# A hybrid decoder trunk on one core: loading each weight half by two transfers of 1024 columns

**Trace summary.** The page is one execution under the profiler, slowest core; times in us unless marked ns, Lnnn a source line. Parts: engine busy times, 40 slices in busy tenths (PEclk is TensorE's granted clock), DMA queues, the critical chain, the costliest instruction groups (busy, mean ns, idle before and its releaser), DMA issues.

```text
span 1627.3 us, 21698 instructions
## 1 busy us (share of the span) xinstructions
PE 1602.9 (99%) x8042; PEld 1341.4 (82%) x8042; DVE 1324.8 (81%) x1151; ACT 1104.6 (68%) x1070; POOL 165.7 (10%) x357
## 2 busy tenths in 40 slices
PE   9999999999999999999999999999999999999996
PEld 7988888888889888888887888888888888888885
DVE  6567756554465677568999999999999999999998
ACT  5355643543444557536688888888978888887885
POOL 0044440000000344403100000000000000000000
PEclk9999999999999999999999999999999999999999
DMA  9744454555545544554899999999999999999994
GB/s 339 280 169 168 169 181 156 216 184 181 195 171 177 182 155 159 192 183 191 324 421 421 421 414 397 421 408 421 409 400 421 403 421 420 402 421 402 422 420 181
DMA packets 71806, 488.90 MB, mean 300 GB/s; under 512 B 8651, under 2 KB 11932, under 8 KB 13212
## 3 DMA queue, kind: packets, MB, share of 16 engines
q1 hardware_dynamic: 68908, 483.37, 75.4%
q10 hardware_dynamic: 2800, 4.23, 0.7%
HBM read 484.94 MB, written 2.62 MB: 300 GB/s over the span
## 4 chain that ended last, share of the span: by engine, by line
PE 67%; DVE 21%; issue 6%; DMA 3%; ACT 2%; DVEq 0%; ACTq 0%; SPq 0%
PE bank L431 15%; PE bank L433 15%; PE bank L432 15%; DVE w_lo L427 8%; PE bank L2030 4%; PE bank L2031 4%; DVE e_bias L427 3%; DMA w_raw<-expert_slabs 3%; PE bank L1808 3%; PE bank L1810 3%; PE bank L1811 3%; DVE e_uy L427 3%; DVE e_v L424 3%; DVE rows L1544 1%; PE bank L2025 1%
## 5 line engine op out<-in xcount | busy, mean ns | idle before, releaser
L427 DVE TENSOR_TENSOR w_lo<-w_raw,w_hi 128x2048 fp32r<-128x2048 f32 x288 | 655.4, 2285 | 200.9 <-ACT w_hi L418 200.2
L418 ACT ACTIVATE w_hi<-w_raw 128x2048 fp32r<-128x2048 f32 x288 | 550.0, 1919 | 360.2 <-PE bank L433 245.7
L431 PE MATMUL bank<-w_hi,hT 128*128 128x512 f32 x784 | 311.9, 398 | 2.1 <-DVE w_lo L1157 1.9
L433 PE MATMUL bank<-w_hi,hT 128*128 128x512 f32 x784 | 306.0, 390 | 0.0
L432 PE MATMUL bank<-w_lo,hT 128*128 128x512 f32 x784 | 305.4, 390 | 0.0
L433 PEld LDWEIGHTS bank<-w_hi,hT 128*128 128x128 f32 x784 | 147.1, 188 | 31.6
L431 PEld LDWEIGHTS bank<-w_hi,hT 128*128 128x128 f32 x784 | 147.4, 188 | 31.2 <-DVE hT L1146 2.7
L432 PEld LDWEIGHTS bank<-w_lo,hT 128*128 128x128 f32 x784 | 147.5, 188 | 28.5
L427 DVE TENSOR_TENSOR e_bias<-w_raw,e_q 128x2048 fp32r<-128x2048 f32 x55 | 125.5, 2283 | 4.3 <-ACT e_q L418 4.3
L427 DVE TENSOR_TENSOR e_uy<-w_raw,e_k 128x2048 fp32r<-128x2048 f32 x56 | 127.9, 2283 | 0.4 <-ACT e_k L418 0.4
L424 DVE TENSOR_TENSOR e_v<-w_raw,hT 128x2048 fp32r<-128x2048 f32 x55 | 125.6, 2283 | 0.8 <-ACT hT L415 0.7
(11 more groups left out here) (361 smaller groups left out, 2865.1 us busy)
## 6 DMA issues: line engine op xcount, KB each, us to landing
w_raw<-expert_slabs SPq DMA_DIRECT2D x334, 1024.0 KB, 8.5
w_raw<-mix_slabs SPq DMA_DIRECT2D x88, 1024.0 KB, 4.8
w_raw<-dense_slabs SPq DMA_DIRECT2D x33, 1024.0 KB, 4.9
bias_lines<-bias ACTq DMA_DIRECT2D x1, 1536.0 KB, 8.3
X<-in_x SPq DMA_DIRECT2D x2, 512.0 KB, 5.9
bias<-bias_lines SPq DMA_DIRECT2D x1, 1024.0 KB, 7.1
yT<-in_ffn_norm_g ACTq DMA_DIRECT2D x2, 512.0 KB, 5.2
v_buf<-expert_slabs SPq DMA_DIRECT2D x1, 1024.0 KB, 4.8
```

The costliest lines, as they stand in the source:

```text
L418: act.activation(hi_slot(n), raw_of(n, early), ACT.Copy).then_inc(hi_ready, 1)
L427: eng.tensor_tensor(lo_slot(n), raw_of(n, early), hi_slot(n), ALU.subtract).then_inc(lo_ready, 1)
L431: pe.matmul(dst, hi, whi, start=first, stop=False, skip_group_check=True)
L433: return pe.matmul(dst, lo, whi, start=False, stop=last, skip_group_check=True)
```

**Old kernel.**

- median of 3 runs: 1627.81 us
- the profiled execution's own time: 1629.09 us
- its span, first to last instruction: 1627.3 us
- TensorE matmul busy: 1602.9 us, 99%
- VectorE busy: 1324.8 us, 81%
- ScalarE busy: 1104.6 us, 68%
- DMA, SyncE's queue (q1): 68,908 packets, 483.37 MB, 75.4% of 16 engines
- loads of halves into `w_raw`: 455: 88 mixer, 33 dense, 334 expert

**Task.**

```python
for l in range(2):
    h = rmsnorm(x, mix_norm_g[l])
    z = h @ w_in[l]                      # 1024 x 8192
    q, k, v, ch, cb, cc, ga, gc = split(z)
    a = diff_attention(q, k, v, ...)     # 8 heads, two softmax maps each
    c = cb * conv3(cc * ch)              # causal, width 3
    merged = sigmoid(ga) * (a @ w_o_attn[l]) + sigmoid(gc) * (c @ w_o_conv[l])
    x = x + merged @ w_o[l]
    h = rmsnorm(x, ffn_norm_g[l])
    if l == 0: f = swiglu(h, dense_w_gate_up, dense_w_down)        # 2816 wide
    else:      f = top-2-of-8 expert swiglu(h, ...)                # 3584 wide, 8 experts
    x = x + f
return rmsnorm(x, final_norm_g)
```

**Modification.** A load of a half is issued as two transfers, one of columns 0 to 1023 and one of columns 1024 to 2047, each of 128 partitions by 4 KB. Both add 16 to the same semaphore, and the three places that count it count 32 in place of 16. A half is taken as landed when both have landed. The two early loads are issued whole as before; only the number that stands in for them is doubled.

```diff
         def load_half(sp, n, src, cyc=0, slot_free=False):
             if n >= RAW and not slot_free:
                 sp.wait_ge(lo_ready, n - RAW + 1 + RAW * cyc)
-            sp.dma_start(w_raw[:, n % RAW, :], src).then_inc(landed[n % RAW], 16)
+            for hf in range(2):
+                cols = slice(HALF // 2 * hf, HALF // 2 * (hf + 1))
+                sp.dma_start(w_raw[:, n % RAW, cols], src[:, cols]).then_inc(landed[n % RAW], 16)
 
         def load_early(sp, n, src):
 
             sp.wait_ge(lo_ready, n - RAW + 1)
-            sp.sem_inc(landed[n % RAW], 16)
+            sp.sem_inc(landed[n % RAW], 32)
             sp.dma_start(early_raw[n], src).then_inc(early_in[n], 16)
...
         def split_hi(act, n, cyc=0):
             opening = is_opening(n, cyc)
             early = opening and n in early_raw
-            act.wait_ge(landed[n % RAW], 16 * (n // RAW + 1) + 16 * cyc)
+            act.wait_ge(landed[n % RAW], 32 * (n // RAW + 1) + 32 * cyc)
...
             def first_split_hi(c):
                 cols = slice(CHUNK * c, CHUNK * (c + 1))
-                act.wait_ge(landed[0], 16)
+                act.wait_ge(landed[0], 32)
```

**Outcome.** Slower: a run takes 1.2% more time than it did.

The change takes 1646.89 us, the median of 4 runs (1646.76 to 1647.31), against 1627.84 us before: a ratio of 1.0116, 95% interval 1.0104 to 1.0128, **19.1 us slower**. The forecast was 1652.2 us in a range of 1631 to 1672, with 0.85 on slower. The profiled execution took 1647.31 us, its span 1645.5 us.

What follows compares the result with a forecast made beforehand. The DMA engines' rate was taken to set the expert stage, TensorE and VectorE within 1.5% of it. Packets +24.3 us and the start +0.1 make +24.4 on 1627.81, so 1652.2 us, range 1631 to 1672.

Steps and rivals of the forecast that it cites:

- (1) to (3): Expert stage: 8 KB packet 314.8 ns, 4 KB packet 159.4 to 163.9 ns; 77 ns more per load, +24.3 us.
- (4): Expert stage, slow stretches such as 1180 to 1200 us at 397 GB/s: their cost was left as it is.
- the 15 us case: Expert stage: if slow stretches vanished with smaller packets, 9 us come back and the sum is 15 us.
- (5): SyncE: 455 more DMA issues at 0.333 us, covered by its 2.0 us wait per load in the expert stage; nothing added.
- (6): Mixer and dense stages, 40 to 740 us: extra packet time and second issue lie in the slack; nothing added.
- (8): Semaphore waits on landed halves: counting 32 in place of 16 costs nothing.
- (7): Start, first half's load: packets cost 77 ns more, second issue covered; +0.1 us, bounds 0 and 0.5.
- (9): TensorE in the expert stage: idle grows from 5 us to about 30, 4%; clock stays 2.4 GHz, costed at nothing.
- A: Expert stage: VectorE or TensorE leads and DMA only keeps up, so no change, 1627.8 us; chance 0.09.
- B: Expert stage: small packets escape what slows long ones; not slower if 4 KB packets take under 158.6 ns; chance 0.07.
- C: DMA queue: each transfer brings some of its fixed time; one tenth showing gives +73 us, 1700; chance 0.04.

Runs made afterwards that it cites:

- one_4k: Kernel before with each half loaded by one transfer of 4 KB rows, the slot's two column halves laid apart; 1641.05 us (1.0083).
- half_bytes: Kernel before, but from the expert layer's 17th half only columns 0 to 1023 are loaded, all engines doing the same work; 1624.54 us (0.9975).
- light_before: Kernel before with less expert compute: wide steps omit hi by lo, VectorE makes half of each lo part from the 17th half; 1618.70 us (0.9940).
- before_long: Kernel before with three additions to an unused semaphore ahead of each load on SyncE; 1628.57 us (1.0002).
- split_alternate: Kernel before with two transfers per half, one of even and one of odd partitions, rows still 8 KB; 1628.71 us (1.0002).
- light_after: The changed kernel with the same compute left out as in light_before; 1647.49 us (1.0117).
- one_4k_long: one_4k with three additions to an unused semaphore ahead of each load on SyncE; 1646.13 us (1.0105).
- split_mixer: Changed kernel, but only mixer and dense halves use two transfers, expert halves one; 1629.41 us (1.0008).

**Why the prediction was right, and where it was not.**

**(1) to (3), the packet price: right.** 77 ns a load from two odd corners of the trace (the start and the output's stores), 76 measured, and 24.3 us against 23.9. The middle between the earlier trace rows is what made it hold; either alone would have been some 36 ns off, so the close hit is luck in part. Its two terms were off and cancelled: 68 ns for the rows and 9 for the second completion write, where one_4k, with one completion write, has the same gap as the change, so the rows cost all of the 76.

**What bounds the kernel: wrong for the kernel before, right for the changed one.** I held that a queue that never empties is served at full rate, so that DMA sets the whole stage, with TensorE and VectorE a little under it. half_bytes and light_before show a stage that both held in turn, and of the two the other engines held it more: without DMA's limit 4 us fall, without theirs 9.7. Alone, DMA would have been the faster side. In the changed kernel the lighter engines gain nothing, so there DMA does set the time. The flaw is in reading a share of 1.00 as full speed. A packet's record also holds time in which it is not served at full rate. Here are the DMA queues of the kernel before in the dense layer, 300 to 400 us, where nearly every load is alone, and then in one dip, 984 to 990 us:

```profile
DMA packets 2719, 19.79 MB, mean 198 GB/s; under 512 B 304, under 2 KB 304, under 8 KB 304
...
q1 hardware_dynamic: 2716, 19.76, 55.4%
```

```profile
DMA packets 289, 2.11 MB, mean 352 GB/s; under 512 B 31, under 2 KB 31, under 8 KB 31
...
q1 hardware_dynamic: 289, 2.11, 99.5%
```

(55.4% x 16 x 100 us - 304 x 9 ns)/2,412 is 366 ns a packet, against 314.8 with more loads behind it. In the dip the share is 99.5% at 352 GB/s, (95.5 us - 0.3)/258 = 369 ns. Slow packets at a full share went with a short queue here, and I took them for a disturbance. Why a packet is slower then, no run here shows.

**(4), slow stretches left as they are: this step failed.** It was the term that made the sum too high. They cost 19.6 - 6.6 = 13.0 us of the stage before (by light_before; 10 us by the profiles of before_long and split_alternate, so 10 to 13) and nothing after, where light_after has no less excess than the change. I had named their going away as the 15 us case at the lower end, with a price of 9 us. The 4 KB rows are no cure in themselves; the new DMA pace left the other engines with slack, so the queue no longer ran short.

**(5), SyncE: wrong by 4 to 5 us.** I costed its issues by their own time and looked no further. one_4k_long against one_4k gives 4.2 to 5.1 us for a longer program alone. The sum in the end: 28.8 us of full price in the light pair, less the 9.7 us that before lost to compute, is the 19.1 measured. By parts it is 13.4 us for the rows (one_4k against the kernel before of its group) and 4.2 for the program, leaving 1.5 for the second transfer itself, inside the scatter. So the forecast of 24.4 us was nearer the 19.1 than its terms were: one of them was 10 to 13 us too high, and the missing one 4 to 5 us the other way. That they partly cancelled is luck.

**(6)** holds within the scatter, by split_mixer. **(8)** holds for the loads after the first: one_4k, which counts 16, has the change's gap. **(7)** was small in size but off: the first half landed 0.6 us later, not 0.1, just over its upper bound of 0.5. Its second issue, 0.42 us, was not hidden by the transfers ahead; the chain from 0 to 45 us shows it, once on SyncE and once in DMA:

```profile
1.70 0.42 SPq L384
2.17 7.36 DMA w_raw<-mix_slabs
```

**(9)** holds: the granted clock stayed at 1.00 in the stage. TensorE's share fell less than foretold, to 793.14 of 807 us, 98% and not 96%, since the stage grew by 14 us and not by 24.

**The rivals.** A's premise was true for a part of the time, and that part is what came back; its outcome, no change, was not met. B's price, under 158.6 ns in the stage, was not met either: (816.2 us / 315 - 18 ns)/16 is 160.8. Yet the slow stretches that it hoped to lose did vanish, for A's reason. C is out: two transfers of 8 KB rows run as fast as one, split_alternate.

**A version faster than both** was not found. split_alternate and before_long equal the kernel before, and half_bytes says that a load path with half of the bytes would give it 4 us.

**What to carry to other kernels.**

When you cut a transfer in two, look at what its rows become and which partitions each part reaches, more than at the number of transfers. Where DMA was the limit, halving the rows cost 76 ns per MB; taking every second partition in each part cost nothing; two blocks of 64 partitions added about a quarter to the kernel's time. Where three engines are within 2% of each other, the price of slowing one was here its own price, 28.8 us, less the 9.7 us that the others held it up before; measure that by making the others lighter, not by their busy shares. Take a share of 1.00 together with GB/s: here a share of 0.995 stood beside 352 GB/s and a share of 1.01 beside 420.

**What was not expected of the hardware.**

- 64 neighbouring partitions per transfer: 225 to 322 GB/s with the DMA engines full, against 421 for every second partition, same rows, same bytes.
- An 8 KB packet took 366 ns where loads were nearly alone and 315 with three or four in the queue.
- Three more instructions per load on SyncE, which only count up a semaphore, cost 4 to 5 us at 4 KB rows, where DMA sets the stage, and nothing that can be told at 8 KB rows. The same with 8 KB rows and lighter engines was not run.
